# Expert weights in 4 KB runs in a decoder block with a hierarchical mixture of experts

**Profiler page.** The page is one execution under the profiler, slowest core; times in us unless marked ns, Lnnn a source line. Parts: engine busy times, 40 slices in busy tenths (PEclk is TensorE's granted clock), DMA queues, the critical chain, the costliest instruction groups (busy, mean ns, idle before and its releaser), DMA issues.

```text
span 2348.2 us, 27204 instructions
## 1 busy us (share of the span) xinstructions
PE 1957.1 (83%) x8980; PEld 1622.6 (69%) x8980; DVE 1096.2 (47%) x1722; ACT 942.9 (40%) x1447; POOL 306.2 (13%) x251
## 2 busy tenths in 40 slices
PE   4078998889889999999988988963898889998880
PEld 1066787678677778787777778963777777777760
DVE  1034322331334333323322124446888888888865
ACT  2023312322322332323322223132777777777751
POOL 0035252260300000000000000012001011000106
PEclk8588779769779585766799999965999999999995
DMA  9672130121012011000111104133999999999965
GB/s 227 31 245 72 46 99 21 61 82 36 28 56 82 1 36 36 1 19 25 43 49 34 40 25 143 49 117 119 346 357 365 351 357 357 363 359 353 366 231 223
DMA packets 204480, 343.46 MB, mean 146 GB/s; under 512 B 15731, under 2 KB 85519, under 8 KB 203764
## 3 DMA queue, kind: packets, MB, share of 16 engines
q1 hardware_dynamic: 184120, 271.42, 33.8%
q0 software_dynamic: 15104, 54.06, 8.8%
q10 hardware_dynamic: 5180, 16.97, 1.8%
HBM read 311.57 MB, written 39.21 MB: 149 GB/s over the span
## 4 chain that ended last, share of the span: by engine, by line
PE 58%; DVE 12%; issue 9%; ACT 7%; DMA 7%; another core or an unknown queue 3%; POOL 1%; ACTq 1%; SPq 1%; DVEq 0%; POOLq 0%
PE bank L1054 19%; PE bank L512 9%; PE bank L654 7%; PE bank L533 7%; PE bank L688 6%; DMA e_raw<-in_w 6%; PE bank L670 4%; DVE e_lo L1042 4%; ACT e_hi L1036 4%; PE bank L639 1%; PE bank L1874 1%; DVE xT_lo L1116 1%; PE bank L1793 1%; DVE y_e L1161 1%
## 5 line engine op out<-in xcount | busy, mean ns | idle before, releaser
L1042 DVE TENSOR_TENSOR e_lo<-e_raw,e_hi 128x1024 fp32r<-128x1024 f32 x376 | 444.5, 1220 | 91.8 <-ACT e_hi L1036 89.6
L1036 ACT ACTIVATE e_hi<-e_raw 128x1024 fp32r<-128x1024 f32 x384 | 390.7, 1052 | 156.4 <-PE bank L1054 101.6
L1054 PE MATMUL bank<-e_hi,xT_hi 128*128 128x512 f32 x512 | 213.4, 417 | 68.0 <-DVE xT_lo L1116 68.0
L1054 PE MATMUL bank<-e_hi,xT_lo 128*128 128x512 f32 x512 | 205.8, 402 | 0.0
L1054 PE MATMUL bank<-e_lo,xT_hi 128*128 128x512 f32 x512 | 205.4, 401 | 0.0
L1054 PEld LDWEIGHTS bank<-e_hi,xT_hi 128*128 128x128 f32 x512 | 100.1, 196 | 100.6 <-issue 73.8
L512 PE MATMUL bank<-h_hi,qk_hi 128*128 128x512 f32 x320 | 143.1, 447 | 6.6 <-DVE qk_lo L445 6.6
L670 PE MATMUL bank<-consts,prob 128*128 128x128 f32 x428 | 126.0, 423 | 26.9 <-ACT prob L769 18.2
L1534 POOL TENSOR_TENSOR e_lo<-e_raw,e_hi 128x1024 fp32r<-128x1024 f32 x8 | 18.5, 2339 | 922.5 <-ACT e_hi L1036 922.5
L1054 PE MATMUL bank<-h_hi,g_hi 128*128 128x512 f32 x256 | 107.6, 420 | 26.0 <-DVE g_lo L956 26.0
L512 PE MATMUL bank<-h_lo,qk_hi 128*128 128x512 f32 x320 | 129.1, 404 | 0.0
(11 more groups left out here) (282 smaller groups left out, 4316.7 us busy)
## 6 DMA issues: line engine op xcount, KB each, us to landing
e_raw<-in_w SPq DMA_DIRECT2D x384, 512.0 KB, 5.9
bg_w<-in_w_ada POOLq DMA_DIRECT2D x16, 1024.0 KB, 5.5
d_y<-y_e ACTq DMA_DIRECT2D x32, 512.0 KB, 6.3
qk_raw<-in_w_in SPq DMA_DIRECT2D x20, 512.0 KB, 6.1
ada_w<-in_w_ada SPq DMA_DIRECT2D x8, 1024.0 KB, 15.1
g_raw<-in_w_in SPq DMA_DIRECT2D x16, 512.0 KB, 3.7
xt<-in_x SPq DMA_DIRECT2D x4, 1024.0 KB, 12.3
v_raw<-in_w_in SPq DMA_DIRECT2D x8, 512.0 KB, 4.6
```

Source lines behind the costliest of these rows:

```text
L1036: A.activation(e_hi[i][:, :, :], e_raw[place % 6][:, :, :], ACT.Copy).then_inc(e_hi_ok, 5 if first and i == 7 else 1)
L1042: V.tensor_tensor(e_lo[i][:, :, :], e_raw[place % 6][:, :, :], e_hi[i][:, :, :].bitcast(F32), ALU.subtract).then_inc(e_lo_ok, 1)
L1054: mm = nc.tensor.matmul(dst, lhs[a], rhs[b], start=first and n == 0, stop=last and n == 2)
```

**Old kernel.**

- time, median of 3 runs: 2359.26 us (2347.08 to 2364.61)
- span of the profiled execution: 2348.2 us
- TensorE, matmuls, busy: 1957.1 us (83%)
- VectorE busy: 1096.2 us (47%)
- ScalarE busy: 942.9 us (40%)
- loads of expert weights: 384 of 512 KB, median 5.9 us to landing
- stores of block outputs: 32 of 512 KB
- expert loop in the chain of waits: about 1640 to 2260 us
- VectorE's two operations of `dve_norm2` (1512 to 1560 us): 8 of 1278 ns and 8 of 1225 ns

**Task.**

```python
h = _rmsnorm(x, norm2_g[l]) * (1 + sc2[:, None]) + sh2[:, None]
x = x + g2[:, None] * _hier_moe(h, ...)

def _hier_moe(h, w_rg, b_rg, w_re, b_re, w1, w3, w2):
    ...
    g_logits = (hf @ w_rg + b_rg).astype(jnp.float32)
    ...
    e_logits = (hf @ w_re + b_re).astype(jnp.float32).reshape(T, N_GROUPS, EXPERTS_PER_GROUP)
    ...
    xs = xpad[row_tok].reshape(n_blk, MOE_BLOCK, D)

    def expert_block(args):
        xb, e = args
        return (jax.nn.silu(xb @ w1[e]) * (xb @ w3[e])) @ w2[e]
    ...
```

**Change tried.** A partition now holds two adjacent rows of `w1` or `w3` (rows 2p and 2p+1 of a group of 256), which lie together in DRAM, so a piece arrives in runs of 4 KB and not of 2 KB. For the product to stay the same, the features of the normalized rows are stored in that order (even ones of all pairs first, then the odd ones), and so are the router's weights. A piece of `w2` is now 128 whole rows of 1024 columns, and not 256 half rows, so both halves of a block's output end together, and ScalarE's copy of the first half moves behind its four pieces of `w2`.

```diff
+        def by_pairs(row):
+
+            return row.rearrange("p (n k) -> p k n", k=2)
...
-            sp.dma_start(e_raw[place % 6][:, :, :], src).then_inc(e_ld[place % 6], 16)
+            sp.dma_start(e_raw[place % 6][:, :, :].rearrange("p k n -> p (k n)"), src).then_inc(e_ld[place % 6], 16)
...
-                    k = 2 * i + kk
+                    k = 4 * kk + i
...
-            for i in range(4):
-                c = 8 + i
-                nc.tensor.wait_ge(e_lo_ok, CHUNKS * (b + 1) + place + i + 1)
-                for kk in range(2):
-                    k = 2 * (i % 2) + kk
-                    mm = three(bank[:, 2 + i // 2, :], (aT_hi[:, k, :], aT_lo[:, k, :]),
-                               (e_hi[c][:, kk, :], e_lo[c][:, kk, :]), k == 0, k == 3)
+            for k in range(4):
+                c = 8 + k
+                nc.tensor.wait_ge(e_lo_ok, CHUNKS * (b + 1) + place + k + 1)
+                for half in range(2):
+                    mm = three(bank[:, 2 + half, :], (aT_hi[:, k, :], aT_lo[:, k, :]),
+                               (e_hi[c][:, half, :], e_lo[c][:, half, :]), k == 0, k == 3)
                 mm.then_inc(e_used, 1)
...
-            A.wait_ge(e_used, CHUNKS * (b + 1) + place + 2)
+            A.wait_ge(e_used, CHUNKS * (b + 1) + place + 4)
             A.activation(y_e[:, 0:HALF], bank[:, 2, :], ACT.Copy).then_inc(ye_act, 1)
...
                 chunk_hi(e + 1, 8 + i, i if last else None, first)
-                if not first and i == 1:
-                    act_y(e - 1)
             if not first:
+                act_y(e - 1)
                 store_y(e - 1)
...
-        w1_v = w1.rearrange("e (k p) n -> (e k) p n", p=P)
-        w3_v = w3.rearrange("e (k p) n -> (e k) p n", p=P)
+        w1_v = w1.rearrange("e (i p k) n -> (e i) p (k n)", p=P, k=2)
+        w3_v = w3.rearrange("e (i p k) n -> (e i) p (k n)", p=P, k=2)
         w2_v = w2.rearrange("e (k p) n -> (e k) p n", p=P)
...
-                src = (w1_v, w3_v)[i // 4][bass.ds(expert * 8 + 2 * (i % 4), 2), :, :]
-                chunk_load(sp, step, i, src.rearrange("k p n -> p k n"))
+                src = (w1_v, w3_v)[i // 4][bass.ds(expert * 4 + i % 4, 1), :, :]
+                chunk_load(sp, step, i, src.rearrange("i p n -> p (i n)"))
...
-                c = slice(i // 2 * HID, (i // 2 + 1) * HID)
-                src = w2_v[bass.ds(expert * 4 + 2 * (i % 2), 2), :, c]
-                chunk_load(sp, step, place + i, src.rearrange("k p n -> p k n"))
+                src = w2_v[bass.ds(expert * 4 + i, 1), :, :]
+                chunk_load(sp, step, place + i, src.rearrange("k p n -> p (k n)"))
...
-            link_v(V.scalar_tensor_tensor(out=tile[:, :], in0=x2[:, t, :], scalar=rstd[:, t:t + 1],
-                                          in1=mod2_row[0][:, :], op0=ALU.mult, op1=ALU.mult))
-            V.tensor_tensor(tile[:, :], tile[:, :], mod2_row[1][:, :], ALU.add).then_inc(xn2_ok, 1)
+            paired = tile[:, :].rearrange("p (k n) -> p k n", k=2)
+            link_v(V.scalar_tensor_tensor(out=paired, in0=by_pairs(x2[:, t, :]), scalar=rstd[:, t:t + 1],
+                                          in1=by_pairs(mod2_row[0][:, :]), op0=ALU.mult, op1=ALU.mult))
+            V.tensor_tensor(paired, paired, by_pairs(mod2_row[1][:, :]), ALU.add).then_inc(xn2_ok, 1)
...
-            sp.dma_start(w_rt[:, :, 0:N_GROUPS], w_rg.rearrange("(k p) n -> p k n", p=P)).then_inc(rt_ld, 16)
-            sp.dma_start(w_rt[:, :, N_GROUPS:], w_re.rearrange("(k p) n -> p k n", p=P)).then_inc(rt_ld, 16)
+            for k in range(2):
+                sp.dma_start(w_rt[:, 4 * k:4 * k + 4, 0:N_GROUPS],
+                             w_rg.rearrange("(i p k) n -> k p i n", p=P, k=2)[k]).then_inc(rt_ld, 16)
+                sp.dma_start(w_rt[:, 4 * k:4 * k + 4, N_GROUPS:],
+                             w_re.rearrange("(i p k) n -> k p i n", p=P, k=2)[k]).then_inc(rt_ld, 16)
...
-                pe.wait_ge(rt_ld, 32)
+                pe.wait_ge(rt_ld, 64)
```

**Predicted.** The prediction took DMA transfers to bound the expert loop: thirty steps, each 1.5 us shorter, give 45 us, less 2 us of costs ahead of the loop, so 2359.26 us falls to 2316 us, 8 in 10 between 2298 and 2343.

**Outcome.** The edit hardly moved the run time (-0.38%).

The changed kernel takes 2348.64 us (median of 20 runs, 2341.11 to 2358.54), the kernel before 2356.49 us in the same comparison (20 runs, 2347.08 to 2370.12). The ratio is 0.9962, with a 95% interval of 0.9945 to 0.9979: faster by 0.4%, 8 us, where 43 (2359.26 to 2316) were forecast. The profiled execution of the changed kernel has a span of 2346.9 us.

What follows compares the result with a forecast made beforehand.

Steps and rivals of the forecast that it cites:

- 20.5 to 19.0: Expert loop: a step falls from 20.5 us to 19.0 us, 1.5 us in each of thirty steps, 45 us in all.
- the transfers set the pace: Expert loop, about 1640 to 2260 us: DMA engines busy throughout at 355 to 365 GB/s bound the step of 20.5 us.
- 87 ns a packet: Weight queue, 1700 to 2200 us: time per packet before the change, from an 86.5% share of 16 engines and 79468 packets.
- 4 KB runs sized at 412 GB/s against 355 to 365: Expert loop: at 412 GB/s a step's weights need 15.3 us instead of 17.7; DMA needs about 18.1 us a step.
- 412 GB/s of a lone load: Load of x ahead of the loop: its 4 KB rows ran at 404 to 413 GB/s, taken as the 4 KB rate.
- about 350 GB/s: Ahead of the loop: rate of the 1 KB rows before the load of x, compared with its 4 KB rows.
- VectorE's 17.6 us a step as its need: Expert loop: VectorE, busy 0.86 of a step or 17.6 us, is a next limit, near TensorE's 18.4 us.
- costs ahead of the loop: Ahead of the loop: sixteen VectorE norm operations with stride two and two more router weight transfers, allowed 2 us.
- counter-case: Expert loop: 4 KB rate fails among gathers and stores, or engine handover keeps 20.3 us steps; 2354 us, within 1% 0.18.
- the ring of raw buffers: Expert loop: six raw buffers hold the weight loads, each taking 6.0 us to land; late landings pass straight into the step.

**Why the prediction was wrong.**

**The main cause.** The expert loop was not paced by its transfers, as the forecast had it. Each step holds a pause of 2.16 us in which VectorE stands: ScalarE, in order, waits for VectorE's copy of the block's output, issues the store, and only then rounds the first piece that VectorE needs next. The change leaves this pause as it was, so the step went only from 20.48 to 20.30 us, where 20.5 to 19.0 was forecast. With the store merely issued two pieces later, the changed kernel took 2313.8 us instead of 2348.6 and the kernel before 2310.3 us instead of 2356.7. With half of the weight bytes left unloaded and the pause kept, the changed kernel still took 2339.8 us, and its step fell by 0.34 us.

**The step that failed first: "the transfers set the pace".** It was read from a DMA share of 1.00. That share adds up the time of every packet, and long ones raise it: the middle packet of 2 KB took 84 ns, the mean one 92.0; of 4 KB, 159 and 177.0. (The forecast's 87 ns a packet divides by the four-byte packets too.) The test of a limit is to ease it: with half the bytes the share fell to 0.65 and the step by 0.3 us. The Trainium skill, in "Perfetto Trace Analysis", section "Identifying the Most-Contended Engine", advises to go by HBM utilization for DMA and not by occupancy (the share of time in use), since 16 engines make occupancy misleading. The traces agree: at shares of 0.98 to 1.01, the loop with 4 KB runs moved 358 to 366 GB/s with the pause and 386 to 396 without it. The bytes moved would not have told it alone: 355 to 365 GB/s looked like a ceiling until a run went past it.

**The second: 4 KB runs sized at 412 GB/s against 355 to 365.** The forecast let the weights of a step take 15.3 us instead of 17.7. The 412 GB/s of a lone load of 4 KB rows were real, and the middle packet in the loop has that speed. But the 355 to 365 GB/s of the loop were taken for what 2 KB runs can give. They can give 386 GB/s and more: with the pause removed and the runs left at 2 KB, the loop moved that much. The rate of about 350 GB/s set beside it belonged to rows of 1 KB. So the term was sized at 2.4 us a step, out of a comparison of a queue held up by the pause with a full one. At the middle packet's length, twelve loads of 128 x 4 KB take 12 x 128 x 159 ns / 16 = 15.3 us and as 256 x 2 KB 12 x 256 x 84 ns / 16 = 16.1 us: 0.9 us apart, and the whole change shortened the step by 0.2 us. The Trainium skill, in "Perfetto Trace Analysis", section "DMA Optimizations", says that batching transfers from 2 KB to 4 KB or 8 KB can dramatically improve throughput; for runs of those lengths, the measurement decides: this kernel's middle packets show 6%, and its time 0.4%.

**The third: VectorE's 17.6 us a step as its need.** Busy time was right (0.86 of a step), but it was taken for a floor that faster loads could bring near. VectorE's need is busy time and the pause that its own copy, the store and ScalarE's next piece form in a ring: 17.6 + 2.2 = 19.8 us. With half of the weight bytes left unloaded, where the loads have room, the step measured 19.96 us.

**What was right.** The costs ahead of the loop are small: the two norm operations of VectorE, now with a stride of two, took 1279 and 1225 ns, against 1278 and 1225 before. The packets were halved and the bytes kept, as said. The forecast's own counter-case, a handover between engines that keeps the step at 20.3 us and the kernel at 2354 us, is what came, to about 5 us; it had been given too little weight (0.18 for a time within 1%), and it was looked for in the ring of raw buffers and not at the store.

**Where the 8 us come from** is not fully settled. The moved copy alone brought nothing (ratio 1.0000, 0.9977 to 1.0022). The `w1` and `w3` runs alone gave 0.9978 (0.9951 to 1.0004), which agrees with a share of the gain but is not clear of zero; the `w2` tiles were not tried alone. VectorE's waits outside the pause went from 0.75 to 0.62 us a step, and to 0.39 with half the bytes. That fits loads that land slightly earlier, but it is argued and not shown.

**What to carry to other kernels.**

A DMA share near 1 is a question and not an answer: halve the bytes in an experiment, or look at whether a faster stretch at the same share exists, before paying for longer runs. In a loop of engines that work in order, look in the timeline for a pause that comes once a step on a busy engine, here VectorE, and follow it through the other engine's instruction order: here a store, waiting in ScalarE's queue for another engine's half of the output, held up work that was ready. Such an issue belongs behind the work that the next engine waits for, and moving it took a few lines. Once it is gone, ask again what the loop waits for: here ScalarE's waits for loads grew from 32.4 to 66.0 us of 500 with 2 KB runs, and from 39.8 to 49.5 with 4 KB runs. And where the length of a run is tested, count the packets: a load written as two adjacent runs of 2 KB still came in 42564 packets, against 42559 written as one run, as its instruction had them joined already.

**What the runs showed of the hardware.**

- The middle packet from DRAM took 84 ns at 2 KB and 159 ns at 4 KB, so 2 KB runs lose only 6% against 4 KB runs. The 1 KB packets of a load ahead of the loop took 48 ns. Doubling the run halved the packets and left the DMA share nearly as it was, 0.98 to 0.99 instead of 1.00 to 1.01.
- With the pause removed, 2 KB and 4 KB runs gave the same step, 18.99 us. At 84 and 159 ns a packet the transfers from 1700 to 2200 us then fill 98% of the engines' time with 2 KB runs ((80843 x 84 + 6656 x 159 ns) / (16 x 500 us)), and 94% with 4 KB runs (47533 x 159 ns / (16 x 500 us)). What holds the second at the same step stays open: ScalarE waits for loads there (49.5 us of the 500), and TensorE is busy for 477.2 us of them.
